# Squares of a norm's eight chunks: added by GpSimd in float32, then one matmul with ones

**Trace summary.** How to read it: one execution, slowest core, us unless ns; L and a number is a source line. 1 busy time by engine, 2 the same in 40 slices (tenths; PEclk the granted TensorE clock), 3 DMA queues, 4 the chain that set the end, 5 groups by cost and what they waited for, 6 DMA issues and landing times.

```text
span 2353.2 us, 32530 instructions; the slowest of 8 cores (2337.3 to 2353.2 us)
## 1 busy us (share of the span) xinstructions
PE 2115.0 (90%) x10800; PEld 986.3 (42%) x10800; DVE 1037.6 (44%) x1453; ACT 1051.9 (45%) x1799; POOL 280.7 (12%) x267
## 2 busy tenths in 40 slices
PE   1877899799998999999997898889998799999994
PEld 0344444344443444444443444434443344444441
DVE  1344665454535740083016675555454582035203
ACT  2555778422236641263126788832225662123211
POOL 4001122111000011001120011211100001100110
PEclk9888999899999999999998999999999899999997
DMA  9368853633332567669751131054322276759771
GB/s 202 73 90 96 103 73 55 143 37 37 36 72 36 124 74 74 82 135 156 73 72 72 19 37 19 1 131 48 38 37 54 36 143 73 77 82 217 72 72 72
DMA packets 295359, 184.92 MB, mean 79 GB/s; under 512 B 219808, under 2 KB 287520, under 8 KB 291616
## 3 DMA queue, kind: packets, MB, share of 16 engines
q0 software_dynamic: 286432, 123.91, 45.4%
q1 hardware_dynamic: 8768, 58.93, 7.1%
HBM read 281.56 MB, written 25.17 MB: 130 GB/s over the span
## 4 chain that ended last, share of the span: by engine, by line
PE 81%; DVE 5%; ACT 4%; DMA 4%; issue 4%; POOL 1%; another core or an unknown queue 1%; DVEq 0%; ACTq 0%; POOLq 0%
PE ps L681 19%; PE ps L670 18%; PE ps L635 14%; PE ps L610 5%; PE ps L650 5%; PE ps L659 4%; PE ps L595 4%; PE ps L544 4%; PE ps L510 2%; PE ps L534 2%; DMA M<-w_ada 1%; ACT X L860 1%; ACT H L809 1%; DMA ring<-w_ff 1%; PE ps L493 1%
## 5 line engine op out<-in xcount | busy, mean ns | idle before, releaser
L670 PE MATMUL ps<-H,ring 128*128 128x512 bf16 x2048 | 455.2, 385 | 20.7 <-ACT H L809 20.0
L681 PE MATMUL ps<-M,ring 128*128 128x512 bf16 x2048 | 451.8, 379 | 0.0
L860 ACT ACTIVATE X<-ps,bias_sb 128x512 bf16<-128x512 f32 (+3 forms) x640 | 362.0, 629 | 73.5 <-PE ps L598 39.1
L635 PE MATMUL ps<-H,ring 128*128 128x512 bf16 x1536 | 364.5, 380 | 0.0
L670 PEld LDWEIGHTS ps<-H,ring 128*128 128x128 bf16 x2048 | 202.4, 99 | 271.2 <-issue 36.3
L681 PEld LDWEIGHTS ps<-M,ring 128*128 128x128 bf16 x2048 | 200.4, 98 | 241.6
L816 ACT ACTIVATE Y<-ps 128x512 f32<-128x512 f32 x128 | 76.3, 596 | 428.6 <-PE ps L681 372.5
L610 PE MATMUL ps<-X,M 128*128 128x512 bf16 (+3 forms) x640 | 227.0, 355 | 44.3 <-ACT X L860 43.9
L934 ACT ACTIVATE Y<-ps 128x512 f32<-128x512 f32 x192 | 114.7, 597 | 322.3 <-PE ps L635 322.2
L1304 DVE TENSOR_TENSOR M<-bias_sb 128x512 bf16<-128x512 f32 x128 | 88.3, 690 | 319.8 <-ACT bias_sb L955 319.6
L635 PEld LDWEIGHTS ps<-H,ring 128*128 128x128 bf16 x1536 | 150.6, 98 | 182.1 <-issue 2.1
(11 more groups left out here) (130 smaller groups left out, 2147.1 us busy)
## 6 DMA issues: line engine op xcount, KB each, us to landing
ring<-w_ff POOLq DMA_DIRECT2D x64, 1024.0 KB, 11.3
ring<-w_in POOLq DMA_DIRECT2D x64, 256.0 KB, 6.6
X<-w_ada POOLq DMA_DIRECT2D x10, 1024.0 KB, 9.9
sqx<-w_ada POOLq DMA_DIRECT2D x10, 1024.0 KB, 11.5
xmix<-M SPq DMA_DIRECT2D x4, 2048.0 KB, 10.6
xff<-X SPq DMA_DIRECT2D x4, 2048.0 KB, 6.7
X<-xmix SPq DMA_DIRECT2D x4, 2048.0 KB, 14.7
outT<-X SPq DMA_DIRECT2D x4, 2048.0 KB, 7.5
```

Source lines behind the costliest of these rows:

```text
L635: mm = e.matmul(out[:], lhsT=k8(s)[:, k, b * 128:(b + 1) * 128], rhs=H[:, t, k, :], start=k == 0, stop=k == KD - 1)
L670: mm = e.matmul(out[:], lhsT=k8(s)[:, k, cc * 128:(cc + 1) * 128], rhs=H[:, hf * 2 + tl, k, :], start=k == 0, stop=k == KD - 1)
L681: mm = e.matmul(out[:], lhsT=k32(s)[:, kc, :], rhs=aT(kc, tl), start=kc == 0, stop=kc == 31)
L860: e.activation(out=PT[:, n % 8, off:TT], in_=ps[n % 3][:, off:TT], func=AF.Exp, bias=bias_sb[:, g, h, j:j + 1], scale=0.125).then_inc(bank ...
```

**Starting point.**

- median of 3 runs: 2407.04 us (2352.13 to 2637.17)
- profiled execution: 2354.72 us, span 2353.2 us (slowest of 8 cores, others from 2337.3)
- PE busy: 2115.0 us, 90%, 10800 matmuls
- DVE busy: 1037.6 us, 44%
- ACT busy: 1051.9 us, 45%
- POOL busy: 280.7 us, 12%, 267 instructions

**Computes.**

```python
def rmsnorm(x, g):
    xf = x.astype(jnp.float32)
    y = xf * lax.rsqrt(jnp.mean(xf * xf, axis=-1, keepdims=True) + RMS_EPS)
    return (y * g.astype(jnp.float32)).astype(x.dtype)

def hybrid_layer(...):                       # x: (8, 2048, 1024), DEPTH = 2
    h = rmsnorm(x, g_mix_pre) * (1.0 + scale_m[:, None]) + shift_m[:, None]
    ...                                      # attention, pooling, convolution
    merged = gates[:, :, 0] * (br_a @ wa) + gates[:, :, 1] * (br_b @ wb) + gates[:, :, 2] * (br_c @ wc)
    y = merged @ w_out
    x = x + gate_m[:, None] * rmsnorm(y, g_mix_post)
    h2 = rmsnorm(x, g_ff_pre) * (1.0 + scale_f[:, None]) + shift_f[:, None]
    y2 = jnp.square(jax.nn.relu(h2 @ w_ff1)) @ w_ff2
    return x + gate_f[:, None] * rmsnorm(y2, g_ff_post)
```

**Change tried.** ScalarE squares chunk 0 in float32 into an accumulator and the others in bf16 into two buffers in turn, for `x` and for `y`. GpSimd adds chunk after chunk into the accumulator and writes the last sum in bf16; one matmul with ones sums it over the partitions. The statistics stand after the same units as before. GpSimd's program now runs through the units as well, with adds, weight loads (`ends_weights`) and, at unit 191, the ones and zeros for the next layer in one order. The diff, cut:

```diff
 SQX_AT = {("f1", 0): (12, 1), ("f1", 1): (21, 1), ("f1", 2): (36, .75), ("f1", 3): (48, .75),
           ("p1", 0): (114, .75), ("p1", 1): (127, .75), ("p1", 2): (194, 1), ("p1", 3): (205, 1)}
+STAT_Y_AT = {("mix", 0): 9, ("mix", 1): 17, ("mix", 2): 25, ("mix", 3): 33,
+             ("f4", 0): 111, ("f4", 1): 113, ("f4", 2): 191, ("f4", 3): 192}
 STAT_AT = {("f1", 0): 20, ("f1", 1): 29, ("f1", 2): 47, ("f1", 3): 59,
            ("p1", 0): 125, ("p1", 1): 138, ("p1", 2): 203, ("p1", 3): 213}
...
-def y_chunk_before(u):
-
-    if 2 <= u < 34:
-        return "mix", (u - 2) // 8, (u - 2) % 8
-    for hf in range(2):
-        v = u - 1 - U_F2[hf]
-        if 0 <= v < 15:
-            return "f4", hf * 2 + v % 2, v // 2
-        if u == (U_F1[1] + 1, U_QKV[0])[hf]:
-            return "f4", hf * 2 + 1, 7
-    return None
+def ends_weights(u):
+
+    if u < 32:
+        return u in (27, 31)
+    if u >= U_QKV[0]:
+        return False
+    hf = 0 if u < U_F1[1] else 1
+    return (u - U_F1[hf]) % 8 == 7 if u < U_F2[hf] else (u - U_F2[hf]) % 2 == 1
 
...
@@ -337,6 +336,14 @@
         mx3 = view(M, 48 * K1, 16 * K1, F32).rearrange("p (k t) -> p k t", k=KD)
 
 
+
+        sqy_of = (sqy[:, 0, :], sqy[:, 1, :])
+        sqx_of = (sqx[:, 0, :], sqx[:, 1, :])
+        accx = sqx[:, 2:4, :].rearrange("p n t -> p (n t)").bitcast(F32)
+        sumx = sqx[:, 4, :]
+        accy = (sqx[:, 5:7, :].rearrange("p n t -> p (n t)").bitcast(F32), bias_sb[:].rearrange("p g h j -> p (g h j)"))
+        sumy = (sqx[:, 7, :], sqy[:, 2, :])
+
         relus = (bias_sb[:].rearrange("p g h j -> p (g h j)"),
...
@@ -479,22 +486,13 @@
 
             def x_stats(nl, what, t):
                 out, full = open_bank(("st", nl, what, t), 6 if what == "p1" else 7)
-                for k in range(KD):
-                    e.wait_ge(sqx_ready.sem, sqx_ready[nl, what, t, k])
-                    mm = e.matmul(out[:], lhsT=ones_bf[:], rhs=sqx[:, k, :], start=k == 0, stop=k == KD - 1)
-                mm.then_inc(full, 1)
-
-            def y_stats(l, what, t, k):
-                b = 6 + (t % 2 if what == "f4" else 0)
-                if k == 0:
-                    open_bank(("st", l, what, t), b)
-                e.wait_ge(sqy_ready.sem, sqy_ready[l, what, t, k])
-                n = sqy_ready.at.get((l, what, t, k), 1) - 1
-                mm = e.matmul(ps[b][:], lhsT=ones_bf[:], rhs=sqy[:, n % 3, :], start=k == 0, stop=k == KD - 1)
-                if k < KD - 1:
-                    mm.then_inc(sqy_read.sem, sqy_read.mark((l, what, t, k)))
-                else:
-                    mm.then_inc(banks.full[b], 1)
+                e.wait_ge(accx_ready.sem, accx_ready[nl, what, t, KD - 1])
+                e.matmul(out[:], lhsT=ones_bf[:], rhs=sumx, start=True, stop=True).then_inc(full, 1)
+
+            def y_stats(l, what, t):
+                out, full = open_bank(("st", l, what, t), 6 + (t % 2 if what == "f4" else 0))
+                e.wait_ge(accy_ready.sem, accy_ready[l, what, t, KD - 1])
+                e.matmul(out[:], lhsT=ones_bf[:], rhs=sumy[t % 2], start=True, stop=True).then_inc(full, 1)
 
             def v_unit(l, t, i, pick, fbank):
...
                             ff1_unit(l, hf, u - U_F1[hf])
                         else:
                             ff2_unit(l, hf, u - U_F2[hf])
-                    before = y_chunk_before(u)
-                    if before and l >= 0:
-                        y_stats(l, *before)
+                    for what, t in tiles_at(STAT_Y_AT, u):
+                        if l >= 0:
...
                     for what, t in tiles_at(stat_at, u):
                         x_stats(layer_of(what, l), what, t)
 
...
@@ -729,41 +727,49 @@
                     gates(l, c)
                 last = l == DEPTH - 1
                 stretch(l, range(0, U_QKV[0] if last else U_END))
-            y_stats(DEPTH - 1, "f4", 3, 7)
+            y_stats(DEPTH - 1, "f4", 3)
 
 
         def scalar_program(e):
-            last_x_stats = [None]
-            squared_y = []
+            last_x_tile = [None]
+            last_y_tile = [None, None]
+            squared_x = [None, None]
+            squared_y = [None, None]
+            turn_y = [1]
 
             def square_x(nl, what, t, k):
+
                 src = x_of(nl, "mix" if what == "f1" else "p1", t)
-                if k == 0:
-                    if last_x_stats[0]:
-                        e.wait_ge(*banks.filled(last_x_stats[0]))
-                    last_x_stats[0] = ("st", nl, what, t)
+                if k == 0 and last_x_tile[0]:
+                    e.wait_ge(accx_ready.sem, accx_ready[last_x_tile[0] + (KD - 1,)])
+                if k > 0:
+                    if squared_x[k % 2]:
+                        e.wait_ge(accx_ready.sem, accx_ready[squared_x[k % 2]])
+                    squared_x[k % 2] = (nl, what, t, k)
+                last_x_tile[0] = (nl, what, t)
                 if what == "f1":
                     e.wait_ge(x_ready.sem, x_ready[nl, "mix", t, k])
                 elif nl > 0:
                     e.wait_ge(x_ready.sem, x_ready[nl - 1, "ff", t, k])
                 elif k % 4 == 0:
                     e.wait_ge(x_start[t][k // 4].sem, x_start[t][k // 4][0])
-                e.activation(out=sqx[:, k, :], in_=src[:, k, :], func=AF.Square).then_inc(
+                e.activation(out=sqx_of[k % 2] if k else accx, in_=src[:, k, :], func=AF.Square).then_inc(
                     sqx_ready.sem, sqx_ready.mark((nl, what, t, k)))
 
             def square_y(l, what, t, k):
-                n = sqy_ready.n
-                if n >= 3:
-                    old = squared_y[n - 3]
-                    if old[3] < KD - 1:
-                        e.wait_ge(sqy_read.sem, sqy_read[old])
-                    else:
-                        e.wait_ge(*banks.filled(("st",) + old[:3]))
-                squared_y.append((l, what, t, k))
+                if k == 0:
+                    if last_y_tile[t % 2]:
+                        e.wait_ge(accy_ready.sem, accy_ready[last_y_tile[t % 2] + (KD - 1,)])
+                    last_y_tile[t % 2] = (l, what, t)
+                else:
+                    n = turn_y[0] = 1 - turn_y[0]
+                    if squared_y[n]:
+                        e.wait_ge(accy_ready.sem, accy_ready[squared_y[n]])
+                    squared_y[n] = (l, what, t, k)
                 key = ("y", l, t, k) if what == "mix" else ("y2", l, t // 2, k, t % 2)
                 e.wait_ge(*banks.released(key))
-                e.activation(out=sqy[:, n % 3, :], in_=y_of(what, t)[:, k, :], func=AF.Square).then_inc(
-                    sqy_ready.sem, sqy_ready.mark((l, what, t, k)))
+                e.activation(out=sqy_of[turn_y[0]] if k else accy[t % 2], in_=y_of(what, t)[:, k, :],
+                             func=AF.Square).then_inc(sqy_ready.sem, sqy_ready.mark((l, what, t, k)))
 
             def reciprocal_root(nl, what, t):
...
 
             def ff1_unit(l, hf, i):
                 key = ("f1", l, hf, i)
-                if i == 0:
-                    e.wait_ge(bias_ready.sem, bias_ready[l, 3])
-                elif i == 1:
-                    e.wait_ge(*banks.filled(("st", l) + (("mix", 3) if hf == 0 else ("f4", 1))))
+                if i < 2:
+                    e.wait_ge(accy_ready.sem, accy_ready[(l,) + (("mix", 3) if hf == 0 else ("f4", 1)) + (KD - 1,)])
                 else:
...
@@ -1431,6 +1435,57 @@
                 e.tensor_tensor(out=w2s[hi, 15:528], in0=w1s[hi, 15:528], in1=w1s[hi, 7:520], op=ALU.add).then_inc(
                     win_ready.sem, win_ready.mark((l, c, t)))
 
+            turn_y = [1]
+            last_sum = [None, None, None]
+
+            def add_y(l, what, t, k):
+
+                if k == 0:
+                    return
+                turn_y[0] = 1 - turn_y[0]
+                acc = accy[t % 2]
+                if k == KD - 1:
+                    if last_sum[t % 2]:
+                        e.wait_ge(*banks.filled(last_sum[t % 2]))
+                    last_sum[t % 2] = ("st", l, what, t)
+                if k > 1:
+                    e.wait_ge(accy_ready.sem, accy_ready[l, what, t, k - 1])
+                e.wait_ge(sqy_ready.sem, sqy_ready[l, what, t, k])
+                e.tensor_tensor(out=sumy[t % 2] if k == KD - 1 else acc, in0=acc, in1=sqy_of[turn_y[0]],
+                                op=ALU.add).then_inc(accy_ready.sem, accy_ready.mark((l, what, t, k)))
+
+            def add_x(nl, what, t, k):
+                if k == 0:
+                    return
+                if k == KD - 1:
+                    if last_sum[2]:
+                        e.wait_ge(*banks.filled(last_sum[2]))
+                    last_sum[2] = ("st", nl, what, t)
+                if k > 1:
+                    e.wait_ge(accx_ready.sem, accx_ready[nl, what, t, k - 1])
+                e.wait_ge(sqx_ready.sem, sqx_ready[nl, what, t, k])
+                e.tensor_tensor(out=sumx if k == KD - 1 else accx, in0=accx, in1=sqx_of[k % 2],
```

(54 more changed lines are left out.)

**Effect.** The edit cost 2.6% of the run time.

The changed kernel took 1.0265 times the time of before, 95% interval 1.0222 to 1.0309. Its profiled execution took 2408.02 us, against 2354.72 us before. The predicted 2337 us (2308 to 2368) was missed, and on the wrong side. The ratio compares only executions in which no die ran clearly slower than the other; in the rest, before and after, the cores of one die or both ran at a lower granted clock (up to 2699.56 us), and the median of before, 2407.04 us, mixes both.

The account below looks back on a forecast made before the run. TensorE, busy for 90% of the span, was taken to set the pace, except where it waits for the norm chain. From 2352 us: MLP -21, opening -3, output projections +6, layer 2 entry +2, last norm +1: 2337 us (2308 to 2368).

Parts of the forecast that it names:

- In the MLP they hide: MLP stretches: the added GpSimd adds, about 1.06 us each, cost no time there; nothing charged.
- The output projection: Two output projections: GpSimd, 1.9 us per unit against 1.73 us of matmuls, becomes slowest and stops ScalarE; +3 us each.
- 24 of the 48 us: Whole kernel: 224 matmuls saved give 48 us at most; credited are 21 us in MLP stretches, 3 us in the opening.
- The 12 us of the second matrix: Second half of the MLP: each norm matmul between groups of 32 costs 0.21 us, saved within the MLP's -21 us.
- The 3 us of the opening: Opening: -3 us credited, the only credit where TensorE already waits for the norm chain.
- The entry into layer 2: Entry into layer 2: memsets, one of 6.92 us, stand ahead of the adds in GpSimd's order; +2 us.
- The price of an add: Each of 224 GpSimd adds: about 1.06 us, the price of its float32 add of nearly this shape.
- The way to the other side: GpSimd's in-order queue: each output projection loses 10 us, the entry 10 us more, giving 2359 us; slower by over 2%: 0.06.

**Why the prediction was wrong.**

**The main cause.** GpSimd's float32 adds read SBUF beside VectorE's instructions with two SBUF inputs, and these wait: the residual step took 751 ns alone and 1338 ns on average beside an add, VectorE's busy time went from 1037.6 to 1117.8 us. Where VectorE had no slack, x is finished later, and TensorE waits for the sum of its squares: 73.4 us in all on core 5, against 17.5 us without adds. With the adds running on scratch data and nobody waiting for them the kernel took 1.0076 times the time of before; with memsets of the same length, all waited for, 0.9903; with neither, 0.9802. The kernels differ most in six stretches: the two output projections, three of the four stretches of first-matrix units, and the entry into layer 2 (its q, k and v units). There an add instead of a memset of its length costs some 62 us on core 5, the length itself some 16 us.

**"In the MLP they hide": wrong, and the largest miss.** The prediction priced the adds by GpSimd's time alone and asked nothing of VectorE. GpSimd's time did hide: with memsets as long as the adds the three first-matrix stretches that hold x adds took 1.3 us more in sum than without. The adds did not: the three took 130.8, 126.5 and 131.2 us instead of 120.5, 112.3 and 118.4 us without adds, 37 us charged with nothing. Where residual work stands, VectorE repeated it every 2.06 us against 1.73 us of matmuls per unit, three units in four, and so only just kept pace; beside adds the repeat was 2.77 us. TensorE's units kept their pace, and the one matmul of x's norm waited, 5.18 and 2.79 us in the first of the three stretches, with the granted clock at 0.50 for the 4 us after the longer wait.

**The output projection: right place, wrong reason, and too small.** The prediction made GpSimd the slowest engine there and charged 3 us for each of two stretches. Against the kernel without adds they grew by 16.7 and 15.8 us. With memsets of an add's length they grew by 6.3 and 5.0 us, the most that the back-pressure of two square buffers and GpSimd's pace can be given. With the adds unawaited they grew by 14.4 and 13.5 us. The two do not add up here, but what the adds do to VectorE is the larger part.

**The gain was put too low.** The prediction counted 24 of the 48 us, and only 3 us for matmuls saved where TensorE waits for the norm chain. With the adds taken out the kernel took 0.9802 times the time of before, a gain of 47 us: nearly the whole 224 x 0.216 = 48 us. On core 5 the output projections went from 83.6 and 82.1 to 72.0 and 73.1 us, 11.6 and 9.0 us less, where the 42 matmuls that each sheds are worth 9.1 us. Waits in TensorE's order were no reason to write off the matmuls next to them. That a norm matmul waiting for its square seven times more often also held up the units behind it would explain the rest; no run took that apart. The 12 us of the second matrix came as forecast. The 3 us of the opening can't be read: the first output projection began at 657.7 to 671.6 us on the cores before and at 664.3 to 682.6 us after.

**The entry into layer 2: too small, and for another reason.** The prediction charged 2 us because memsets, one of 6.92 us, stand ahead of the adds. In the kernel without adds the same memsets stand there and the entry took 60.7 us, as before (60.5 us), with 14 matmuls (3 us) fewer; so they may have cost what the prediction said, but hardly more. With memsets as long as the adds it took 64.0 us, with the adds unawaited 68.2 us, with the change as it is 69.0 us.

**The price of an add was nearly right.** 1.06 us had been taken from a neighbouring shape; alone it took 1.16 us. What a price from one engine's row can't show is what the instruction does to its neighbour. On core 5 the trace of before held one such meeting of 512 columns: a multiply of VectorE with two SBUF inputs, beside GpSimd's adds for the pooling branch, took 953 ns, where 15 others of its line took 692 ns. All other instructions of 512 columns that met GpSimd's adds there had a PSUM input.

**The way to the other side.** The prediction named GpSimd's order as the danger and gave it 2359 us, with 0.06 for slower by over 2%. It had the output projections and the entry, but not the mechanism, and left out the first-matrix stretches, in which most was lost. With the order kept and the adds gone the kernel was the fastest of all.

**What to carry to other kernels.**

Before work goes to GpSimd, look at what VectorE does beside it: an add that reads SBUF is paid for by VectorE's instructions with two SBUF inputs, here with 0.3 to 0.8 us per meeting on average, while beside a memset they lose nothing, and an instruction with a PSUM input loses nothing beside an add. Read an engine's room from the stretch in question, not from its share of the span; VectorE was 44% busy overall and without slack while residual work stood among the units of the first MLP matrix. Adds for y alone, which meet such work less often, left the kernel 1.15% faster than before; the sums of x were left out in that run, so what x would cost in its old form beside them was not tried.

**What was not expected of the hardware.**

- Of VectorE's instructions with 512 columns, those with two SBUF inputs went from 684 to 1066 ns, from 751 to 1338 ns, from 687 to 1469 ns and from 690 to 999 ns on average beside an add; those with one PSUM and one SBUF input, or PSUM alone, stayed at 688 and 684 ns.
- Adds from two chains that follow each other without a gap can hold one VectorE instruction for all of them: 3.82 us instead of 0.69 us, twice on core 5.
- GpSimd pays too, but less: its y adds took 1156 ns alone and 1303 ns beside VectorE.
- Memsets of GpSimd cost VectorE nothing: 751 ns for the residual step in all 70 meetings of one run.
- After a wait of 5.18 us TensorE's granted clock was 0.50 for 4 us, and 96 matmuls took 22.67 instead of 20.88 us.
- What the adds cost beyond their length, and what their length costs, roughly added up: 62.5 and 62.2 us, 15.9 and 15.6 us on core 5; 66.5 and 60.0, 20.6 and 14.1 us by the median core.
